# Split values as the stationary operand in a hybrid decoder layer on eight cores

## The chip, the cores and the metric

The kernel runs on the 8 cores of one Trainium2 chip, all with the same program and different tokens. The metric is the device time of the slowest core in microseconds (us). Engines are TensorE (PE, with PEld for its weight loads), VectorE (DVE), ScalarE (ACT), GpSimd (POOL) and SyncE (SP), which issues the DMAs.

## What is computed

A decoder layer over 2048 tokens of width 1024, in float32. Two token mixers read the same normalised input; mixer B is what the change is about.

```python
hn = rms_norm(h, attn_norm_gain)
qa, ka, va, qb, kb, vb = split(hn @ w_in)          # QK norm and partial rotary follow on q and k
oa = banded_attention(qa, ka, va, 127, sinks)      # mixer A: 8 query heads, 2 key heads, window 128
ob = dilated_attention(qb, kb, vb)                 # mixer B: 8 heads, patterns (128,1) (512,4) (2048,16)
h = h + concat(oa, ob) @ w_out
h = h + square(relu(rms_norm(h) @ w_up)) @ w_down
```

In both mixers the scores go through a softmax and the probabilities p are multiplied by the values: `o = sum(p * v) / sum(p)`. Heads have 64 dimensions.

## The kernel before

Each core holds 11 tiles of 128 tokens: 2 tiles of its own queries and 9 more with the keys that they see. The input projection runs in 57 chunks (one tile, 256 output columns), each in two halves of 12 matmuls. A float32 operand is split into two float32r parts, hi (a copy rounded by ScalarE) and lo (the rest, by a VectorE subtraction), and a product is hi*hi + hi*lo + lo*hi, three matmuls. Five chunks make keys and values of mixer A; then come four units (u = 0 to 3) of 13 chunks, each for two heads of B: 2 query chunks ("q", four heads of both mixers) and 11 key and value chunks ("kv_b").

Attention is cut in 32 items, 8 per unit: items 8u to 8u+3 of mixer A, 8u+4 to 8u+7 of mixer B. An A item has 3 or 4 key tiles, a B item 8, in blocks of up to 4. Its steps are

- score: TensorE makes scores in two alternating banks, VectorE adds the mask and takes the least (`least`, L1043);
- exp: ScalarE turns the row into probabilities and their sum (L773);
- turn_p: TensorE transposes a block of probabilities (L1097) into one of two banks of t_ps; ScalarE (L782, even turns) or VectorE (L1052, odd turns) copies it to probsT;
- values: TensorE multiplies the block with its values into one of two halves of o_ps (L1191), in plain float32, with probabilities stationary and 64 value columns moving; after the last block VectorE divides by the sum into mix (L1062, L1064).

The order of steps is one list made by `schedule()`. Every engine walks the same list and does its own part of each step, in order. `attention_beats` lays an item's blocks out in beats: a block's turn_p in one beat, its values two beats later. `spread` puts the beats of unit u-1's B items and unit u's A items between the halves of unit u's chunks. Unit 3's B items come after the last chunk (the tail), between the pieces of the output projection ("out", t, m), the residual ("h", t) and its transposes ("turn_h"). ("piece", w) is the splitting of a weight piece (L692 on ScalarE, L919 on VectorE), ("read", c) the reading of a chunk from proj_ps: ScalarE takes the queries or keys (L743), VectorE the values (L977), and TensorE may start chunk c + 2 only after both. ("norm", n) is three VectorE instructions (L1004 to L1008), then two small ones on ScalarE, then a chain on GpSimd (L842 to L867), after which ("turn_qk") transposes.

The values of B lie in v_b, two units' worth. After the mixers the MLP (from about 312 us) streams w_up and w_down.

Of the kernel before, what the change touches and what calls it, by code (L numbers as in the profile page):

```python
# [5 lines left out]
P = 128  # L6
F32 = mybir.dt.float32
F32R = mybir.dt.float32r
# [63 lines left out]
EARLY_BEATS = (4, 6, 8, 9)  # L72

# [124 lines left out]
def attention_beats(gis):  # L198
# [6 lines left out]
    beats += [[] for _ in range(len(blocks) + 2)]  # L205
    first = len(beats) - len(blocks) - 2
    for n, (gi, k) in enumerate(blocks):
# [8 lines left out]
        beats[first + n + 2].insert(0, ("values", gi, k))  # L216
    return beats
# [21 lines left out]
def schedule():  # L239
# [20 lines left out]
    for u in range(UNITS):  # L260
# [49 lines left out]
        for k in range(halves):  # L310
            c = CHUNKS_A + CHUNKS_U * u + k // 2
            steps += [("chunk", c, k % 2)] + [("read", c)] * (k % 2 and c >= LATE_READS) + g[k]
# [13 lines left out]
    for k, beat in enumerate(beats):  # L326
# [7 lines left out]
        if k == mixed + 2:  # L334
            tail += [out[0].pop(0), ("h", 0)]
        elif k > scored and len(out[1]) > 1:
            tail.append(out[1].pop(0))
    tail += out[1][:-3] + [("turn_h", 0, 0), out[1][-3], ("turn_m", 1, 2), out[1][-2], ("turn_h", 0, 1)]
    tail += out[1][-1:] + [("h", 1), ("up", 0), ("turn_h", 1, 0), ("turn_h", 1, 1), ("up", 1)]
    return steps + tail  # L340

# [6 lines left out]
def split_phase(nc, x, x_columns, positions, attn_gain, w_in, w_out, mlp_gain, w_up, w_down, head_consts, own_mask,  # L348
# [12 lines left out]
    with ExitStack() as ctx:  # L361
# [15 lines left out]
        with nc.sbuf_tensor("mlp_gain_row", [P, D], F32) as room:  # L377
            mlp_gain_row = room[:]
        kT_a = sb("kT_a", [P, KV_A, LOCAL_TILES * P], F32R)

        qT = sb("qT", [P, 4, 2, TOK], F32R)
        v_b = sb("v_b", [P, 2, TILES, P])
# [5 lines left out]
        pT = sb("probsT", [P, 2, BLOCKS * P])  # L388
# [15 lines left out]
        x_ss, x_var, x_ln, x_root, x_inv, x_tmp = (  # L404
            sb(f"x_{k}", [P, TILES]) for k in ("ss", "var", "ln", "root", "inv", "tmp"))
        g_ss, g_var, g_ln, g_root, g_inv, g_tmp = (sb(f"g_{k}", [P, NORMS, 8]) for k in
                                                   ("ss", "var", "ln", "root", "inv", "tmp"))
# [5 lines left out]
        x_ring.append(v_b[:, 1].rearrange("p t n -> p (t n)")[:, 0:D])  # L413
        dve_junk = v_b[:, 0].rearrange("p t n -> p (t n)")[:, 0:D]
        junk = pT[:].rearrange("p b n -> p (b n)")
        hg = (v_b[:, 0, 0:KT, :].rearrange("p t n -> p (t n)"), probs[0][:, 0:D])
# [27 lines left out]
        pv_done, den_done, o_read = sem("pv_done"), sem("den_done"), sem("o_read")  # L444
        out_done, own_landed, h_ready, hg_ready = sem("out_done"), sem("own_landed"), sem("h_ready"), sem("hg_ready")
# [11 lines left out]
        hi_seq = {s: k for k, s in enumerate(s for s in use if s[0] != "turn_p")}  # L457
# [210 lines left out]
        def _(act):  # L668
# [59 lines left out]
            def read_chunk(c):  # L728
# [10 lines left out]
                elif kind == "kv_b" and raw_slot("k_b", t) >= RAW_KA:  # L739
# [5 lines left out]
                                     scale=x_inv[:, t:t + 1]).then_inc(raw_out, 1)  # L745

# [29 lines left out]
            def turn_p(gi, k):  # L776
                tu = use["turn_p", gi, k]
                if tu % 2 == 0:
                    blocks = len(in_blocks(keys_of(gi))[k])
# [774 lines left out]
```

## Time and profile before

| | us |
|---|---|
| median of 3 runs (505.16 to 507.16) | 505.39 |
| the profiled execution | 506.17 |
| its span on the slowest core (cores: 501.3 to 504.4) | 504.4 |
| TensorE busy | 488.0 |
| VectorE busy | 309.3 |
| ScalarE busy | 244.9 |
| GpSimd busy | 130.3 |

The span goes from the first to the last instruction of the slowest core. TensorE's matmuls are pipelined and their ends are modelled, so its busy time counts overlaps as busy; distances between starts tell its pace. "Idle before" is an engine's idle time before an instruction, and "<-" names what released it.

### The profile page before, as it was taken

Reading aid. Unit: us, or ns where it says so; the run is one execution under the profiler, and the core shown is the slowest. Engines: PE = TensorE matmul, PEld = TensorE weight load, DVE = VectorE, ACT = ScalarE, POOL = GpSimd, SP = SyncE. Lnnn points to the kernel's source line nnn. Section 1 sums busy time; section 2 is a strip of 40 time slices with the busy share of each in tenths; the row PEclk is TensorE's granted clock in tenths of the full one; section 3 lists DMA queues with packets and bytes.
Section 4 is the critical chain, followed back from the end, with each engine's and each line's share of the span. In section 5 each row is a group of like instructions: output and inputs, shape, how many; then the busy total and the mean of one; then the engine's idle time right before and its main releaser. Section 6 shows DMA issues by size and latency. Waiting matters only on the chain. (4 is left out here: it accounts for less than half of the span.)

```text
span 504.4 us, 9447 instructions; the slowest of 8 cores (501.3 to 504.4 us)
## 1 busy us (share of the span) xinstructions
PE 488.0 (97%) x3601; PEld 462.3 (92%) x3601; DVE 309.3 (61%) x594; ACT 244.9 (49%) x461; POOL 130.3 (26%) x280
## 2 busy tenths in 40 slices
PE   6999798999999999999999999999999999999996
PEld 6989798999999999999998888999889998999885
DVE  3687766787349674488777557355555555555553
ACT  3566743645335543446464451554545445444540
POOL 0487947563434441334305100000000000000000
PEclk8999989999999999999999999999999999999999
DMA  6955921211003010032220520476665666655622
GB/s 117 301 182 193 284 101 66 84 43 43 1 2 122 6 43 1 1 111 100 84 84 1 140 71 1 160 221 193 188 192 175 188 188 188 187 175 200 179 75 83
DMA packets 17757, 60.23 MB, mean 119 GB/s; under 512 B 2224, under 2 KB 2480, under 8 KB 17712
## 3 DMA queue, kind: packets, MB, share of 16 engines
q1 hardware_dynamic: 17712, 59.63, 38.3%
q8 instruction: 29, 0.48, 0.4%
q14 instruction: 16, 0.13, 0.1%
HBM read 58.57 MB, written 1.05 MB: 118 GB/s over the span
## 5 line engine op out<-in xcount | busy, mean ns | idle before, releaser
L1138 PE MATMUL proj_ps<-w_hi,xT_hi 128*128 128x256 f32 x456 | 133.8, 294 | 1.9 <-DVE w_lo L919 1.2
L1140 PE MATMUL proj_ps<-w_hi,xT_lo 128*128 128x256 f32 x456 | 129.5, 284 | 0.0
L1139 PE MATMUL proj_ps<-w_lo,xT_hi 128*128 128x256 f32 x456 | 129.5, 284 | 0.0
L1357 DVE TENSOR_TENSOR w_lo<-w_stage,w_hi 128x1024 fp32r<-128x1024 f32 x60 | 73.5, 1226 | 31.3 <-ACT w_hi L1334 31.3
L1138 PEld LDWEIGHTS proj_ps<-w_hi,xT_hi 128*128 128x128 f32 x456 | 87.7, 192 | 3.0 <-DVE w_lo L919 1.6
L1139 PEld LDWEIGHTS proj_ps<-w_lo,xT_hi 128*128 128x128 f32 x456 | 87.8, 193 | 0.1
L1140 PEld LDWEIGHTS proj_ps<-w_hi,xT_lo 128*128 128x128 f32 x456 | 87.7, 192 | 0.0
L1334 ACT ACTIVATE w_hi<-w_stage 128x1024 fp32r<-128x1024 f32 x60 | 63.2, 1054 | 30.2 <-PE s_ps L1406 29.1
L1255 PE MATMUL up_ps<-xT_hi,w_hi 128*128 128x256 f32 (+1 forms) x272 | 76.6, 282 | 0.5 <-PEq L361 0.3
L1257 PE MATMUL up_ps<-xT_hi,w_lo 128*128 128x256 f32 (+1 forms) x272 | 76.5, 281 | 0.0
L1256 PE MATMUL up_ps<-xT_lo,w_hi 128*128 128x256 f32 (+1 forms) x272 | 76.5, 281 | 0.0
L1255 PEld LDWEIGHTS up_ps<-xT_hi,w_hi 128*128 128x128 f32 x272 | 51.8, 191 | 2.3 <-issue 1.0
L1256 PEld LDWEIGHTS up_ps<-xT_lo,w_hi 128*128 128x128 f32 x272 | 51.8, 190 | 1.2
L1257 PEld LDWEIGHTS up_ps<-xT_hi,w_lo 128*128 128x128 f32 x272 | 51.9, 191 | 0.0
L743 ACT ACTIVATE own_rows<-proj_ps,x_inv 128x128 f32<-128x128 f32 (+1 forms) x57 | 21.7, 381 | 52.8 <-PE proj_ps L1140 49.2
L1344 ACT ACTIVATE relu<-up_ps 128x256 f32<-128x256 f32 x32 | 12.3, 384 | 57.0 <-PE up_ps L1257 57.0
L1366 DVE CAST hidden_hi<-hidden 128x256 fp32r<-128x256 f32 x32 | 9.4, 294 | 49.8 <-ACT hidden L1346 49.8
L813 POOL TENSOR_TENSOR w_stage<-w_stage,attn_gains 128x1024 f32<-128x1024 f32 (+1 forms) x18 | 33.6, 1883 | 12.6 <-DMA w_stage<-w_in_in 12.6
L1097 PE MATMUL t_ps<-ident,probs 128*128 128x128 f32 x216 | 32.9, 275 | 3.8 <-DMA probs<-x_in 2.2
L842 POOL TENSOR_TENSOR g_tmp<-g_root 128x8 f32<-128x8 f32 (+2 forms) x18 | 4.5, 251 | 115.1 <-ACT g_root L752 115.0
L773 ACT ACTIVATE probs<-probs,neg_max 128x1024 f32<-128x1024 f32 (+2 forms) x32 | 29.0, 905 | 8.5 <-DVE neg_max L1043 8.5
L1191 PEld LDWEIGHTS up_ps<-v_b,probsT 128*128 128x128 f32 x256 | 31.8, 192 | 0.4
(144 smaller groups left out, 916.6 us busy)
## 6 DMA issues: line engine op xcount, KB each, us to landing
w_stage<-w_up_in SPq DMA_DIRECT2D x32, 512.0 KB, 3.4
w_stage<-w_down_in SPq DMA_DIRECT2D x32, 512.0 KB, 4.2
w_stage<-w_in_in SPq DMA_DIRECT2D x16, 512.0 KB, 4.8
w_stage<-w_out_in SPq DMA_DIRECT2D x8, 512.0 KB, 4.1
probs<-x_in SPq DMA_DIRECT2D x6, 512.0 KB, 9.5
mix<-x_in SPq DMA_DIRECT2D x4, 512.0 KB, 11.7
w_stage<-w_in_in SPq DMA_DIRECT2D x4, 256.0 KB, 8.4
v_b<-x_columns_in SPq DMA_DIRECT2D x2, 512.0 KB, 7.0
```

Source lines behind the costliest of these rows:

```text
L773: nc.scalar.activation(row, row, ACT.Exp, scale=-1.0, bias=neg_max[:, gi % PROBS, last:last + 1], accum_out=den[:, gi % DENS:gi % DENS + 1 ...
L813: nc.gpsimd.tensor_tensor(blocks, blocks, by, ALU.mult).then_inc(w_scaled, 1)
L1097: ins = nc.tensor.transpose(t_ps[:, tu % 2, k, :], rows[:, (first + k) * P:(first + k + 1) * P], ident[:])
L1138: nc.tensor.matmul(out, xT_hi[:, t, k, :], hi[:, :, k, :], start=(k == 0), stop=False)
L1139: nc.tensor.matmul(out, xT_hi[:, t, k, :], lo[:, :, k, :], start=False, stop=False)
L1140: ins = nc.tensor.matmul(out, xT_lo[:, t, k, :], hi[:, :, k, :], start=False, stop=(k == KT - 1))
L1191: ins = nc.tensor.matmul(o_ps[:, gi % 2, 0:HD], pT[:, p_slot[gi, k], b * P:(b + 1) * P], v, start=(k + b == 0), stop=(k == len(groups) - 1 ...
L1255: nc.tensor.matmul(out, w_hi[:, k, :], rows_hi[:, :, k, :], start=(k == 0), stop=False)
L1256: nc.tensor.matmul(out, w_hi[:, k, :], rows_lo[:, :, k, :], start=False, stop=False)
L1257: ins = nc.tensor.matmul(out, w_lo[:, k, :], rows_hi[:, :, k, :], start=False, stop=(k == KT - 1))
L1334: nc.scalar.activation(w_hi[:, (IN_PIECES + n) % SLOTS, :], stage[:, k % STAGES_2, :], ACT.Copy) \
L1357: nc.vector.tensor_tensor(w_lo[:, slot, :], stage[:, k % STAGES_2, :], w_hi[:, slot, :].bitcast(F32), ALU.subtract).then_inc(w_lo_done, 1)
```

## The change

Mixer B's products of probabilities and values are made another way; mixer A's stay.

- **Values.** v_b becomes float32r, a ring of 16 slots, each with hi and lo of a tile for both heads. In ("read", c) ScalarE copies hi from proj_ps after its keys, VectorE subtracts to get lo. `value_slots` gives each tile a slot; ScalarE waits for the last values step of the tile that held it. In one place per unit the read of a chunk moves behind a values step (`V_FREED`).
- **Probabilities.** A turned block of B is copied rounded by ScalarE (hi) and subtracted by VectorE (lo), always both.
- **Products.** For each key tile one matmul: the 128 stationary columns are (hi, lo) of the 64 value dimensions, the 256 moving columns are (hi, lo) of 128 queries. The output is turned: dimensions on partitions, queries in columns.
- **Back.** After the last block ScalarE copies the left half of the output, VectorE adds the right half to it (o_halves), and a new step ("back", gi), one beat later, multiplies it with two stacked identities (`both`), which sums the two 64-row halves and turns the result back; VectorE then divides as before.
- The tail gets one beat more. Squares, logarithms and rings that shared room with v_b and probsT are placed elsewhere.

```diff
@@ attention_beats
-    beats += [[] for _ in range(len(blocks) + 2)]
-    first = len(beats) - len(blocks) - 2
+    after = 2 + (item(gis[-1])[1] == "b")
+    beats += [[] for _ in range(len(blocks) + after)]
+    first = len(beats) - len(blocks) - after
...
+    for n, (gi, k) in enumerate(blocks):
+        if item(gi)[1] == "b" and k == len(in_blocks(keys_of(gi))) - 1:
+            beats[first + n + 3].insert(0, ("back", gi))
@@ schedule
-            steps += [("chunk", c, k % 2)] + [("read", c)] * (k % 2 and c >= LATE_READS) + g[k]
+            read = [("read", c)] * (k % 2 and c >= LATE_READS)
+            if u and k == V_FREED:
+                g[k][1:1] = read
+                assert g[k][0] == ("values", items(u - 1, "b")[1], 1)
+                read = []
+            steps += [("chunk", c, k % 2)] + read + g[k]
...
-        elif k > scored and len(out[1]) > 1:
+        elif k > scored and len(out[1]) > 3:
@@ scalar engine, read_chunk
+                if kind == "kv_b":
+                    slot, held = v_slots[u, t]
...
+                        act.wait_ge(pv_done, max(values_seq[v] for v in values_seq if item(v[1])[0:2] == (held[0], "b")
+                                                 and held[1] in keys_of(v[1])) + 1)
+                    nc.scalar.activation(v_b[:, slot, :, 0:HD], proj_ps[:, c % 2, P:2 * P].rearrange("p (e d) -> p e d", d=HD),
+                                         ACT.Copy, scale=x_inv[:, t:t + 1]).then_inc(v_hi_done, 1)
@@ scalar engine, turn_p and values
+                if split_p(gi):
                     act.wait_ge(t_done, tu + 1)
                     pT_free(act, gi, k)
+                    nc.scalar.activation(pT_b[:, p_slot[gi, k], 0, cols], turned, ACT.Copy).then_inc(t_hi_done, 1)
...
+                act.wait_ge(pv_done, values_seq["values", gi, k] + 1)
+
+                wait(act, o_back, back_seq["back", gi])
+                nc.scalar.activation(o_halves[:], o_ps[:, gi % 2, 0:P], ACT.Copy).then_inc(o_copied, 1)
@@ vector engine, read_chunk, turn_p, values, back
+                    dve.wait_ge(v_hi_done, TILES * u + t + 1)
+                    nc.vector.scalar_tensor_tensor(v_b[:, slot, :, HD:], proj_ps[:, c % 2, P:2 * P].rearrange("p (e d) -> p e d", d=HD),
+                                                   x_inv[:, t:t + 1], v_b[:, slot, :, 0:HD].bitcast(F32), ALU.mult,
+                                                   ALU.subtract).then_inc(v_out, 1)
...
+                    dve.wait_ge(t_hi_done, hi_seq["turn_p", gi, k] + 1)
+                    hi, lo = (pT_b[:, p_slot[gi, k], part, cols] for part in range(2))
+                    nc.vector.tensor_tensor(lo, turned, hi.bitcast(F32), ALU.subtract).then_inc(t_free[tu % 2], 1)
...
+                dve.wait_ge(o_copied, back_seq["back", gi] + 1)
+                nc.vector.tensor_tensor(o_halves[:], o_halves[:], o_ps[:, gi % 2, P:2 * P], ALU.add).then_inc(o_summed, 1)
+
+            def back(gi):
+                dve.wait_ge(o_back, back_seq["back", gi] + 1)
+                divide(gi, o_ps[:, gi % 2, 2 * P:2 * P + HD])
@@ tensor engine
-                    ins = nc.tensor.matmul(o_ps[:, gi % 2, 0:HD], pT[:, p_slot[gi, k], b * P:(b + 1) * P], v,
-                                           start=(k + b == 0), stop=(k == len(groups) - 1 and b == len(groups[k]) - 1))
+                    if group == "b":
+                        ins = nc.tensor.matmul(o_ps[:, gi % 2, 0:2 * P], v_b[:, v_slots[u, t][0], e, :], pT_b[:, p_slot[gi, k], :, cols],
+                                               start=begins, stop=ends)
...
+            def back(gi):
+
+                pe.wait_ge(o_summed, back_seq["back", gi] + 1)
+                nc.tensor.matmul(o_ps[:, gi % 2, 2 * P:2 * P + HD], o_halves[:], both[:], start=True, stop=True).then_inc(o_back, 1)
```

## Rows read from the trace of the kernel before

**Rows 1.** The page: its head, and the tensor engine's line of busy time.

```profile
span 504.4 us, 9447 instructions; the slowest of 8 cores (501.3 to 504.4 us)
...
PE 488.0 (97%) x3601; PEld 462.3 (92%) x3601; DVE 309.3 (61%) x594; ACT 244.9 (49%) x461; POOL 130.3 (26%) x280
```

**Rows 2.** Busy by stretch: length, PE, PEld, DVE, ACT, POOL, clock, DMA.

```profile
60.00:70.00 10.00, 6.93 (x46) 6.93 (x47) 4.43 (x9) 3.78 (x11) 8.42 (x9) 0.83 0.58 209
...
222.00:276.00 54.00, 53.98 (x445) 52.75 (x444) 41.51 (x97) 30.95 (x65) 16.73 (x45) 1.00 0.21 69
```

**Rows 3.** Waits of the tensor engine: us in total, times, longest.

```profile
PE t_ps L1150 <- POOL own_rows L867: 3.3, 1, 3.3
...
PE proj_ps L1213 <- DVE xT_lo L955: 0.4, 1, 0.4
```

**Rows 4.** Instructions that read v_b: the values' matmuls of mixer B.

```profile
L1191 PE MATMUL up_ps<-v_b,probsT x256: 217/275/275, 113.5 to 305.4; 128*128 128x64 f32 x128
```

**Rows 5.** Timeline, weight loads of one block: start, length, engine, line.

```profile
206.97 0.98 PEld L1191 LDWEIGHTS up_ps<-v_a,probsT 128*128 128x128 f32 x8
```

**Rows 6.** Timeline of a projection half, two neighbouring matmuls.

```profile
157.10 0.28 PE L1138 MATMUL proj_ps<-w_hi,xT_hi 128*128 128x256 f32 x1
157.22 0.28 PE L1139 MATMUL proj_ps<-w_lo,xT_hi 128*128 128x256 f32 x1
```

**Rows 7.** Timeline of unit 1 around chunk 24 and item 4.

```profile
115.30 0.60 ACT L782 ACTIVATE probsT<-t_ps 128x512 f32<-128x512 f32 x1
...
116.82 1.00 PE L1191 MATMUL up_ps<-v_b,probsT 128*128 128x64 f32 x8
...
117.07 0.69 DVE L1043 CUSTOM_DVE_ANT_0 probs<-s_ps,own_mask_rows 128x512 f32<-128x512 f32 x1
117.66 0.61 PE L1097 MATMUL t_ps<-ident,probs 128*128 128x128 f32 x4
...
117.87 0.35 ACT L743 ACTIVATE own_rows<-proj_ps,x_inv 128x128 f32<-128x128 f32 x1
118.01 1.23 DVE L919 TENSOR_TENSOR w_lo<-w_stage,w_hi 128x1024 fp32r<-128x1024 f32 x1 [0.23 <-ACT w_hi L692]
...
119.15 0.34 DVE L977 TENSOR_SCALAR v_b<-proj_ps,x_inv 128x128 f32<-128x128 f32 x1
...
119.41 0.68 DVE L1004 TENSOR_TENSOR squares<-own_rows 128x512 f32<-128x512 f32 x1
...
120.13 1.00 PE L1191 MATMUL up_ps<-v_b,probsT 128*128 128x64 f32 x8
...
120.93 0.16 DVE L1062 RECIPROCAL den_inv<-den 128x1 f32<-128x1 f32 x1
```

**Rows 8.** Groups by line: count, busy us, mean ns, idle before.

```profile
L743 ACT ACTIVATE own_rows<-proj_ps,x_inv 128x128 f32<-128x128 f32 (+1 forms) x57 | 21.7, 381 | 52.8 <-PE proj_ps L1140 49.2 <-POOL x_inv L826 3.2
...
L955 DVE TENSOR_TENSOR xT_lo<-t_ps,xT_hi 128x512 fp32r<-128x512 f32 (+2 forms) x20 | 12.4, 635 | 9.3 <-ACT xT_hi L726 9.2
...
L1064 DVE TENSOR_SCALAR mix<-up_ps,den_inv 128x64 f32<-128x64 f32 x32 | 9.1, 284 | 1.1
```

**Rows 9.** Timeline, the same place in units 2 and 3.

```profile
180.35 1.00 PE L1191 MATMUL up_ps<-v_b,probsT 128*128 128x64 f32 x8
...
181.56 0.15 DVE L1062 RECIPROCAL den_inv<-den 128x1 f32<-128x1 f32 x1
...
240.38 1.00 PE L1191 MATMUL up_ps<-v_b,probsT 128*128 128x64 f32 x8
...
241.02 0.16 DVE L1062 RECIPROCAL den_inv<-den 128x1 f32<-128x1 f32 x1
```

**Rows 10.** Timeline of unit 2, the second A item's values.

```profile
202.17 0.15 DVE L1062 RECIPROCAL den_inv<-den 128x1 f32<-128x1 f32 x1
202.27 0.78 PE L1191 MATMUL up_ps<-v_a,probsT 128*128 128x64 f32 x6
```

**Rows 11.** Timeline of the tail: out (1,4), out (0,7), turn_h (0,0).

```profile
292.16 0.48 PE L1213 MATMUL s_ps<-xT_hi 128*128 128x512 f32 x1
...
300.91 0.47 PE L1213 MATMUL proj_ps<-xT_hi 128*128 128x512 f32 x1 [0.38 <-DVE xT_lo L955]
...
306.94 0.60 PE L1097 MATMUL t_ps<-ident,v_b 128*128 128x128 f32 x4
```

## Prediction before the run

> **What bounds the kernel now.** I read the page's head, then busy time by stretch, the waits, TensorE's groups, and the order of instructions where the change works. The head gives TensorE 488.0 us of a 504.4 us span [rows 1]. That busy time is modelled and overlapping, so I go by start-to-start distances. In the last unit (222 to 276 us) TensorE has no visible idle time and VectorE is busy 41.51 of 54 us [rows 2]. The largest wait of TensorE is 3.3 us, for GpSimd, at about 60 us [rows 3]; in 60 to 70 us the mean granted clock is 0.83 [rows 2]. So from 80 us on the order on TensorE is the time: each column removed is a gain unless the other engines then arrive late.
>
> **TensorE: removed and added.** A B item has 8 key tiles in 2 blocks, so 16 items have 32 blocks and 128 products. The trace shows 256 pairs of load and matmul for them [rows 4]: each float32 product runs as two pairs. Eight pairs at 206.97 us take 0.98 us of loading, a load being 0.19: (0.98 - 0.19) / 7 = 0.113 each, 0.90 a block [rows 5]. From one block's first matmul at 116.82 to the next transpose at 117.66 us it is 0.84 [rows 7]. I take 0.87. A new product is one pair of 256 moving columns, split operands; the projection's pairs of that form start 0.12 us apart [rows 6], so 0.48 a block. Saved: 32 x 0.39 = 12.5 us (bounds 0.36 and 0.42: 11.5 and 13.4). Added: 16 "back" products, float32 with 64 columns, each two pairs of about 0.11: 3.5 us. Net on TensorE alone: -9.0 us.
>
> The Trainium skill ("FP8 and Floating Point Precision", TensorE Precision Notes) says true FP32 takes four passes through the array. Four times 64 columns are the 256 columns of the new product, so by that rule in array columns the exchange would save nothing, and the sum would be 3.5 us of back products; by the rows it is -9.0. The trace disagrees with that use of the rule: it shows two pairs, each 0.11 us apart.
>
> **ScalarE and VectorE: added.** Each value read (44) now takes ScalarE a second read beside the 0.38 us one, and VectorE waits for it; queued behind the first, I charge 0.27 us of delay (up to 0.38). VectorE's own read stays near 0.35. Each of the 32 turned blocks costs ScalarE a copy (0.60) and then VectorE a subtraction (0.64, like xT_lo), where one of the two copied it [rows 8, 7]: 16 more on each engine. Each item adds a ScalarE copy of 128x128 (0.38) and a VectorE add (0.35). The divide (0.16 + 0.28) moves behind the back product. Together VectorE gains about 16 x 0.6 + 16 x 0.35 = 15 us and ScalarE 44 x 0.3 + 16 x 0.6 + 16 x 0.35 = 28 us. Both fit in 200 us. What counts is where they are late. The DMA queue's order is unchanged, and GpSimd's work too.
>
> **The new wait.** Back stands one beat after the item's last values: TensorE has only a transposed block, a score piece and a projection half to do meanwhile. VectorE must reach the add through its own queue. In unit 1, item 4: the queue after chunk 24 is piece 11 (118.01), the value read (119.15), the norm, and then item 4's divide at 120.93 [rows 7]. That divide is where the add will stand. Ahead of it the queue gains one subtraction (the block at 115.30 was ScalarE's): 0.57 with overlap. So the add starts at 121.5, and back can start at 121.85 + 0.05 = 121.9. TensorE reached the end of chunk 25's first half at 120.13; with two blocks shortened it is there at 120.13 - 0.78 = 119.35. Stall: 2.5 us. Behind back on TensorE is everything else: values of item 5, the next transpose, the next chunk. Unit 2 has divide 181.56 and TensorE 180.35; there the block was VectorE's already: 181.56 + 0.40 - (180.35 - 0.78) = 2.4. Unit 3 has 241.02 and 240.38; the norm there follows the end of chunk 50, itself 0.39 earlier, and the value read adds 0.27: 241.02 - 0.39 + 0.27 + 0.40 = 241.3, against 239.6: 1.7 [rows 9]. Sum 6.6 us. If VectorE's queue gave way completely it would be 0; if nothing overlaps, 8.
>
> **A second wait.** The last B item of units 1 and 2 is now divided after back, and so after a norm. In unit 2 the values of the next A item but one start at 202.27, while VectorE leaves the norm at 202.17 [rows 10]. They need item 15 divided (o_ps has two halves): 202.17 + 0.27 + 0.45 + 0.05 = 202.94, TensorE is there at 202.27 + 0.22 = 202.5. So 0.45 twice, 0.9 (0 to 2).
>
> **The tail.** From 286 to 292 us no projection half stands between the beats. TensorE's beat would be transposes 0.36, score about 0.6, values 0.48 and half a back 0.11: 1.55. VectorE's would be 0.6 subtraction, 0.75 masking, and half of add and divide 0.4: 1.75. ScalarE's exponential also stands ahead of the copy for back 28. Following the order with these durations, back 28 waits 0.8, out (1,4) 0.4 for the last masking (it starts about 292.4, before 292.16), back 29 0.3, out (0,7) 0.9 for the split of turn_m (its wait was 0.38 [rows 3, 11]) and back 31 0.3 behind residual and piece 28. So turn_h comes at about 306.8 against 306.94 [rows 11]: the ideal gain of 8 x 0.39 - 4 x 0.22 = 2.2 us is given back with 2.1 us of new stall. Bounds: 0.5 and 4.
>
> **The start.** In unit 0 ScalarE gets 11 more reads. The wait of 3.3 us is GpSimd's own chain, and TensorE is ahead of it, which covers five of them (1.4 us); uncovered they would cost that. The first masking and exponentials come some 0.3 later; the last keys' norm too: 0.6 together (0 to 1.5).
>
> **Sum.** -9.0 + 6.6 + 0.9 + 2.1 + 0.6 = +1.2 us. The profiled execution took 506.17 us (span 504.4, 1.8 around it), 0.8 above the median of 505.39. Applied to the median: **506.6 us**.
>
> **Rivals.**
> (a) The engines keep up: VectorE's queue absorbs most of it, for instance because the norm or piece ahead of the add starts earlier than now. The stalls sum to 10.2; half of them gone gives 505.4 - 9.0 + 5.1 = 501.5, nearly all gone 498. For it: VectorE is busy only 77% even in unit 3 [rows 2], and the gain on TensorE is certain. Against: at these three places its queue runs almost without a gap up to the divide [rows 7]. It decides once the stalls sum to less than 9.0 - 2.5 = 6.5 us, that is once a unit's is near 1 us. Chance 0.24, ends on the faster side.
> (b) The clock falls at the new stalls. After the 3.3 us wait the stretch of 60 to 70 us ran at a mean grant of 0.83 [rows 2, 3]: 10 us x 0.17 / 0.5 = 3.4 us at 1.2 instead of 2.4 GHz, worth 1.7 us. Stalls of 2.5 us are near that length. Each core that falls at two or three of them loses 3.4 to 5.1 us, and the slowest core is the time: 510 to 511.7. Against: shorter waits, as 0.4 us, brought no fall. Chance 0.15.
> The Trainium skill ("TensorE: Matmul & The Clock Gate", Part 1) has an idle TensorE fall to half clock after an idle window; the row at 60 to 70 us agrees with the fall.
> (c) More places stall than I followed (value reads late for a chunk, the subtraction late for its values, in unit 3 with its extra pieces): 0.5 to 1 us a unit more, 508.5 to 510. Chance 0.15.
> The forecast, stalls and gain about equal, 503 to 508: 0.46.
>
> **Range and chances.** The 0.46 case is the core; reaching to (a) at its half and to (b) at its low end gives 500.5 to 511, with about 0.2 outside. Half a per cent is 2.5 us: within 502.9 to 507.9 is "no change", about what a measurement of this kernel can tell. Slower than that: (b), (c) nearly whole and a little of the forecast, 0.31. Faster: (a) and a little, 0.25. Same: 0.44.
>
> **What would show it.** On TensorE the B values as 128 pairs 0.12 us apart, and 32 pairs for back; a wait of TensorE for the sum of halves at item 4, 12 and 20, of 1.5 to 2.5 us each, the largest in the list of waits; small ones in the tail, and for the mix divide in units 1 and 2; granted clock 1.00 from 80 us on. Wrong would be: those waits under 1 us (then faster), pairs of the new form over 0.15 us apart or a clock below 1.00 in the units (then slower), or VectorE's subtraction much above 0.65.

## The result, and the profile after

The changed kernel takes 510.83 us (median of three executions, 510.34 to 511.66), the kernel before beside it 505.63. The ratio is 1.0102, 95% interval 1.0083 to 1.0121: slower by 1.0%. In some executions the cores of one die are held at a lower clock whatever the kernel (one of the changed kernel took 559.0 us); those are left out of every time given here.

The page of after (slowest core, number 3; head and busy time) answers to [rows 1].

```profile
span 509.9 us, 9400 instructions; the slowest of 8 cores (504.0 to 509.9 us)
...
PE 485.9 (95%) x3505; PEld 455.9 (89%) x3505; DVE 324.7 (64%) x627; ACT 267.5 (52%) x537; POOL 130.1 (26%) x280
```

TensorE issues 96 pairs fewer and is busy 2.1 us less, VectorE gains 15.4 and ScalarE 22.6 us of work, and the span grows by 5.5 us. TensorE works 95% of it, where it was 97%: time went into waits. The instructions of the new products and of back (count; ns shortest, median, longest; first and last start) answer to [rows 4]:

```profile
L1282 PE MATMUL up_ps<-probsT,v_b x128: 277/283/415, 114.4 to 310.2; 128*128 128x256 f32 x128
...
L1293 PE MATMUL up_ps<-both_halves,o_halves x32: 218/273/324, 122.5 to 312.0; 128*128 128x64 f32 x32
```

TensorE's waits on core 3 (us in total, times, longest), against [rows 3]:

```profile
PE up_ps L1293 <- DVE o_halves L1151: 5.5, 5, 1.7
...
PE up_ps L1286 <- issue: 0.8, 2, 0.4
...
PE proj_ps L1313 <- DVE xT_lo L1026: 0.8, 1, 0.8
```

The wait of back for the sum of the halves is the largest of all. All eight cores show it, with 5.4 or 5.5 us. Now unit 1 in order of time, on core 7, whose clock stayed at full speed (start, length, engine, line; in brackets the idle time ahead and what ended it). It answers to [rows 7]; core 7 runs some 3 us ahead of the core shown there.

```profile
115.25 1.22 DVE L990 TENSOR_TENSOR w_lo<-w_stage,w_hi 128x1024 fp32r<-128x1024 f32 x1
...
115.35 0.29 ACT L854 ACTIVATE o_halves<-up_ps 128x128 f32<-128x128 f32 x1
...
116.39 0.35 DVE L1038 SCALAR_TENSOR_TENSOR v_b<-proj_ps,x_inv,v_b 128x128 fp32r<-128x128 f32 x1
...
116.52 0.28 PE L1230 MATMUL proj_ps<-w_hi,xT_lo 128*128 128x256 f32 x1
116.65 0.68 DVE L1079 TENSOR_TENSOR squares<-own_rows 128x512 f32<-128x512 f32 x1
...
118.09 0.17 DVE L1083 TENSOR_SCALAR g_var<-g_ss 128x8 f32<-128x8 f32 x1
118.17 0.28 DVE L1151 TENSOR_TENSOR o_halves<-o_halves,up_ps 128x128 f32<-128x128 f32 x1
...
118.51 0.43 PE L1293 MATMUL up_ps<-both_halves,o_halves 128*128 128x64 f32 x2 [1.71 <-DVE o_halves L1151]
```

ScalarE's copy of its half began at 115.35, and the sum could have begun at its end, 115.64. VectorE was in the piece, then the value read, then the 1.6 us of the norm. TensorE's last product started at 116.52, the next was due at 116.64: back is 1.87 us late. The queue is the one that the prediction drew, with 2.5 us. Units 2 and 3 answer to [rows 9]; in unit 3 VectorE also splits q between the norm and the sum:

```profile
180.07 0.43 PE L1293 MATMUL up_ps<-both_halves,o_halves 128*128 128x64 f32 x2 [1.71 <-DVE o_halves L1151]
...
238.64 1.72 DVE L1090 TENSOR_TENSOR qT<-t_ps,qT 64x256 fp32r<-64x256 f32 x4
240.39 0.29 DVE L1151 TENSOR_TENSOR o_halves<-o_halves,up_ps 128x128 f32<-128x128 f32 x1
...
240.73 0.43 PE L1293 MATMUL up_ps<-both_halves,o_halves 128*128 128x64 f32 x2 [1.50 <-DVE o_halves L1151]
```

Nine of the twelve back products of units 1 to 3 wait for nothing. The one of item 5 (core 7) and its neighbours:

```profile
123.87 0.28 PE L1230 MATMUL proj_ps<-w_hi,xT_lo 128*128 128x256 f32 x1
123.99 0.33 PE L1293 MATMUL up_ps<-both_halves,o_halves 128*128 128x64 f32 x2
124.14 0.72 PE L1282 MATMUL up_ps<-probsT,v_b 128*128 128x256 f32 x4
124.70 0.60 PE L1187 MATMUL t_ps<-ident,probs 128*128 128x128 f32 x4
```

It starts 0.12 behind the projection's last matmul, as any step does; the values follow 0.15 later and take 0.56, where a block that stands behind no back product takes 0.48 (121.65 to 122.13). So such a back product costs TensorE 0.23 us.

The second wait, core 7 again, unit 1; [rows 10] show the same place in unit 2:

```profile
139.12 0.17 DVE L1083 TENSOR_SCALAR g_var<-g_ss 128x8 f32<-128x8 f32 x1
...
139.39 0.28 DVE L1141 TENSOR_SCALAR mix<-up_ps,den_inv 128x64 f32<-128x64 f32 x1
...
139.78 0.85 PE L1286 MATMUL up_ps<-v_a,probs_room 128*128 128x64 f32 x6 [0.42 <-issue]
...
139.79 0.73 ACT L832 ACTIVATE probs<-probs,neg_max 128x513 f32<-128x513 f32 x1 [1.22 <-DVE mix L1141]
...
140.66 0.66 PE L1187 MATMUL t_ps<-ident,probs 128*128 128x128 f32 x4
```

The divide of the last B item (139.39) stands behind the norm, and two instructions wait for it: the A values, as forecast, and ScalarE's exponential of the last A item, which I had not seen: the ring of sums has four columns (`DENS`), so the exponential of an item waits for the divide of the item four before. The transposes of that item wait for it in turn.

In the tail (core 7), out (1,4), out (0,7) and turn_h (0,0) start at 294.27, 300.67 and 306.50, against 292.16, 300.91 and 306.94 of [rows 11]; only out (0,7) waits visibly, 0.78 us. Core by core at full clock, the tail from the last chunk on takes as long as before, within 0.1 us.

**The clock.** Busy time by stretch on core 0, whose back product starts at 119.35 us, then 110 to 128 us on core 7 (length, PE, PEld, DVE, ACT, POOL, clock, DMA share, GB/s), as in [rows 2]:

```profile
118.00:120.00 2.00, 0.65 (x5) 0.65 (x6) 1.93 (x6) 0.42 (x2) 0.20 (x1) 0.96 0.76 252
120.00:122.00 2.00, 2.00 (x11) 2.00 (x11) 0.93 (x4) 0.53 (x2) 1.67 (x5) 0.50 0.03 10
122.00:124.00 2.00, 2.00 (x14) 2.00 (x13) 1.29 (x4) 1.20 (x3) 1.76 (x6) 0.68 0.00 0
124.00:128.00 4.00, 4.00 (x36) 4.00 (x36) 1.78 (x5) 1.54 (x5) 4.00 (x4) 1.00 0.00 0
```

```profile
110.00:128.00 18.00, 16.18 (x134) 15.80 (x133) 12.57 (x34) 10.64 (x26) 8.47 (x15) 1.00 0.09 31
```

On core 0 the clock falls from 2.4 to 1.2 GHz half a us after the stall of 1.9 us has ended and stands there for about 3.4 us: 0.04, 0.50 and 0.32 of two us each are 1.7 us lost. In the profiled execution five of the eight cores (0, 1, 2, 3, 5) have this fall; in that of the kernel before none has.

To keep clock and waits apart below, each core's span times its mean granted clock is called its span at full clock, and the rest the clock's part, both averaged over the eight cores of every execution used. Kernels before on the three chips had 499.9, 499.9 and 500.3 at full clock.

```
kernel                   median  ratio to before [95%]       at full clock  clock's part
before                   505.4   1                           499.9          2.6
after                    510.83  1.0102 [1.0083, 1.0121]     503.4          3.5
norm_later               510.28  1.0093 [1.0074, 1.0113]     503.4          3.5
norms_later              504.86  0.9983 [0.9972, 0.9994]     498.9          2.6
back_later               507.57  (one execution)             501.2          2.9
products_in_float32      518.72  1.0263 [1.0243, 1.0283]     511.6          3.2
before_norms_later       505.44  (two executions)            499.9          2.3
norm_early_in_unit_1     507.14  1.0033 [1.0009, 1.0057]     499.9          3.4
norm_later_weigh_later   506.53  1.0012 [0.9991, 1.0033]     500.5          2.6
back_rounded             503.14  0.9939 [0.9918, 0.9959]     497.2          2.6
norms_later_float32*     513.05  1.0125 [1.0105, 1.0145]     507.2          2.4
after_dens5*             510.70  1.0083 [1.0066, 1.0101]     503.2          3.5
rounded_tail*            504.02  0.9952 [0.9937, 0.9967]     497.5          3.0
rounded_all_later*       505.95  0.9994 [0.9985, 1.0004]     498.5          3.5
* on the chip whose kernel before has 500.3: take 0.4 off to compare
```

So 3.5 of the 5.2 us between the medians are waits and work at full clock. The clock's part grew by 0.9 on the mean core and by about 2 on the slowest (3.3 to 3.8 before, by chip, and 5.6 after), and the slowest is the time.

### The profile page after: what moved, and what is told of

Same layout as the page of the kernel before. It is cut to its first block and busy times, and to the rows that moved or that the text cites. A ratio compares the mean times of both kernels' runs of the same rounds, so it can differ in the third digit from the quotient of the medians.

```text
span 509.9 us, 9400 instructions; the slowest of 8 cores (504.0 to 509.9 us)
## 1 busy us (share of the span) xinstructions
PE 485.9 (95%) x3505; PEld 455.9 (89%) x3505; DVE 324.7 (64%) x627; ACT 267.5 (52%) x537; POOL 130.1 (26%) x280
## 5 line engine op out<-in xcount | busy, mean ns | idle before, releaser
L1038 DVE SCALAR_TENSOR_TENSOR v_b<-proj_ps,x_inv,v_b 128x128 fp32r<-128x128 f32 x44 | 15.4, 350 | 24.1 <-ACT v_b L803 23.7
```

## Experiments

### norm_later: is the norm what makes back wait?

```diff
-        norms = {..., 18 if u == 0 else 13: ("k_b", u, 0), 21 + (u + 1 == UNITS): ("k_b", u, 4)}
+        norms = {..., 18 if u == 0 else 17: ("k_b", u, 0), 21 + (u + 1 == UNITS): ("k_b", u, 4)}
```

> In units 1 to 3 the norm of the first k_b group (DVE, L1079 to L1083, 1.4 us) moves four half-chunks later, so that it no longer stands between the split of the last probabilities and the addition (L1151) of the first B item. Nothing else changes. Theory A (the wait before the first back product of each unit is DVE's norm ahead of the addition): the three waits of the trace after (1.7 us each of visible idle, 1.9 with the matmul tail) vanish or fall under 0.5, worth 4 to 6 us: 505.5 to 507.5 us against the changed kernel's 511.3; the wait for the divide behind the second norm stays. With it (theory B, the clock falls that the trace shows at 110 to 128 us on five cores come from that wait): the 110:128 stretch stands at 1.00 on all cores and the slowest core gets another 1.7 us, 504 to 506. Rival: the addition is late for another reason (ACT's copy or the queue of DVE), or the norm delays the next items' splits in its new place: 509.5 to 511.5.

Measured: 510.28 us, and at full clock the same 503.4 as after: no gain. TensorE's waits on its slowest core (3):

```profile
PE up_ps L1286 <- issue: 3.5, 2, 2.2
...
PE up_ps L1293 <- DVE o_halves L1151: 2.3, 6, 1.1
```

The waits of back fell from 5.5 to 2.3 us; in units 1 and 2 only 0.2 of 1.7 is left. (In unit 3 the split of q still stands ahead and leaves 1.1 of 1.5 us; the rest are small ones of that unit and the tail.) But the A values now wait 2.2 us in unit 1 and 1.3 in unit 2, where it was 0.4. The reason is in the timeline of VectorE on core 3:

```profile
139.53 1.60 DVE L1079 TENSOR_TENSOR squares<-own_rows 128x512 f32<-128x512 f32 x1
...
141.16 0.69 DVE L1081 TENSOR_REDUCE g_ss<-squares 128x8 f32<-128x512 f32 x1
141.88 1.03 DVE L1083 TENSOR_SCALAR g_var<-g_ss 128x8 f32<-128x8 f32 x1
...
143.00 0.28 DVE L1141 TENSOR_SCALAR mix<-up_ps,den_inv 128x64 f32<-128x64 f32 x1
```

The squares take 1.60 us instead of 0.68, the last step 1.03 instead of 0.17, and the divide behind them comes 1.8 us late. GpSimd at that time:

```profile
136.82 6.05 POOL L884 TENSOR_TENSOR w_stage<-w_stage,attn_gains 128x1024 f32<-128x1024 f32 x3
```

With its first norm later, GpSimd came later to the three weighings, and these now lie over the second norm, which the changed kernel keeps apart from them. Of the expectation, the waits of back came out as said (but for unit 3's), and no core falls at 110 to 128 us; the time was that of the rival, which had named a late split where it was a late divide.

### norm_later_weigh_later: is it the collision?

```diff
-            for k, at in enumerate((18, 19, 20)):
+            for k, at in enumerate((23, 24, 25) if u else (18, 19, 20)):
                 g[at].append(("weigh", 8 + 4 * u + k))
```

> The kernel norm_later (510.5 us) with POOL's three weighings of the next unit's weights in units 1 and 2 moved from half-chunks 18 to 20 to 23 to 25, behind the second norm. Theory A (in norm_later the second norm on DVE ran while POOL weighed: its squares took 1.60 us where 0.68 is usual and its last step 1.03 where 0.17 is, and so the divide behind it came late and PE waited 2.2 us at the A values in units 1 and 2): with POOL idle there the norm takes its usual 1.55 us, the waits at the A values fall to 0.4 or less, 3 to 5 us less: 505.5 to 507.5. Rival (the divide is late because the whole chain is, not because of POOL): 509 to 511.

Measured: 506.53 us, 3.8 less. VectorE on core 5, the same two instructions:

```profile
135.59 0.68 DVE L1079 TENSOR_TENSOR squares<-own_rows 128x512 f32<-128x512 f32 x1
...
137.03 0.17 DVE L1083 TENSOR_SCALAR g_var<-g_ss 128x8 f32<-128x8 f32 x1
...
137.69 0.85 PE L1286 MATMUL up_ps<-v_a,probs_room 128*128 128x64 f32 x6 [0.42 <-issue]
```

Durations and the wait of 0.42 are those of after. The collision is shown. The Trainium skill ("SBUF — State Buffer", Who interferes with whom) has an instruction of VectorE with two inputs from SBUF contend with one of GpSimd that reads SBUF, and the squares are such an instruction; the trace agrees with 1.60 against 0.68 us. At full clock this kernel is 2.9 us below after: 1.5 in each of units 1 and 2 and 0.4 in unit 3, less a new wait of 0.2, are 3.2 us of visible idle time that had cost 2.9.

### norms_later: the second norm too

```diff
-  18 if u == 0 else 17: ("k_b", u, 0), 21 + (u + 1 == UNITS): ("k_b", u, 4)}
+  18 if u == 0 else 17: ("k_b", u, 0), 21 if u == 0 else 23 - (u + 1 == UNITS): ("k_b", u, 4)}
```

> The kernel norm_later, and in units 1 and 2 also the norm of the second k_b group moves from half-chunk 21 to 23, behind the divide of the last B item. Theory A: the wait of the A values (L1286) for that divide and the wait of the exponential of the fourth A item for the same divide vanish, worth 0.7 to 1.1 us in each of the two units: 1.5 to 2.2 us below norm_later, 503.5 to 506. Rival: those waits are set by the length of back product, addition and divide themselves and not by the norm: within 0.5 us of norm_later.

Measured: 504.86 us, the ratio's interval just below 1. The waits at the A values are gone from the list; the weighings are back in their old place, now ahead of the norm and not over it. Against norm_later_weigh_later it is 1.7 us less at full clock: the second wait, two times 0.8 (the moved weighings, the other difference of the two kernels, are taken to cost nothing; no run moves them alone). (The 5.4 us against norm_later are this and the collision, so the expected step of 1.5 to 2.2 was exceeded for a reason that it did not name.)

### before_norms_later: would the old kernel gain as well?

The same two moves in the kernel before.

> The kernel before the change with the two norms of the k_b groups moved as in norms_later (half-chunk 13 to 17 in units 1 to 3, 21 to 23 in units 1 and 2), and nothing else. Theory (the old place of the norms cost the kernel before nothing, since PE showed no wait behind them there; the gain of norms_later over the changed kernel is a repair of the change's own waits): within 0.5% of the kernel before, 504 to 507 us. Rival (the norms were in the way before, too, and norms_later gains for a reason that has nothing to do with the change): 499 to 502 us.

Measured: 505.38 and 505.49 us beside 505.3 for the kernel before on that chip; 499.9 at full clock, as before. Two executions give no interval, but 6 us are ruled out. The norms cost nothing before the change; in norms_later their move repairs what the change brought about.

### norm_early_in_unit_1: one wait alone, and the clock

```diff
-  18 if u == 0 else 17: ("k_b", u, 0)
+  18 if u == 0 else 13 if u == 1 else 17: ("k_b", u, 0)
```

> The kernel norms_later (504.9 us) with the first k_b norm back at half-chunk 13 in unit 1 alone, so that one wait of 1.7 us before the back product returns, and it alone. Theory A (the wait, and a span at half clock that follows it on most cores, as the five of eight cores at 110 to 128 us in the trace of the changed kernel): spans of the cores 1.9 longer and 1.6 more on the cores with the fall, 3 to 4 us on the slowest: 507.5 to 509. Rival (the falls at 110 to 128 have another cause, the wait costs only itself): 506.3 to 507, and no fall at 110 to 128 on any core, or one in norms_later as well.

Measured: 507.14 us, 2.3 more than norms_later: 1.0 at full clock, and the clock's part grows by 0.8 on the mean core and by 1.3 on the slowest. On core 3 back starts at 120.62 us after its wait; the stretches behind it, then 110 to 128 us on core 1:

```profile
120.00:122.00 2.00, 1.38 (x8) 1.38 (x9) 1.93 (x8) 0.42 (x2) 0.75 (x4) 0.77 0.56 213
122.00:124.00 2.00, 2.00 (x11) 2.00 (x10) 0.82 (x2) 1.21 (x2) 1.77 (x4) 0.50 0.00 0
124.00:126.00 2.00, 2.00 (x17) 2.00 (x16) 0.70 (x4) 0.51 (x2) 1.84 (x7) 0.88 0.00 0
```

```profile
110.00:128.00 18.00, 16.19 (x134) 15.81 (x133) 13.22 (x34) 10.24 (x25) 7.78 (x16) 1.00 0.09 30
```

With the wait, two of eight cores fall here (3 and 6); in after it was five; in norms_later, before_norms_later and back_later, which lack it, none. In norm_later, whose 2.2 us wait lies at 141 to 143 us, four cores have the fall in 128 to 160 instead. Over all eight executions the clock's part grows by 0.8, half of the 1.7 that a fall costs, so about half of the cores fall (an estimate). Both theories had a part wrong: the wait costs 1.0 and not 1.9, and the fall does come, but not on most cores.

Other traces show the same elsewhere. In after_dens5, below, four cores fall at 110 to 128, and one (core 1) falls behind the wait of 1.72 us in unit 2, with a grant of 0.66 and 0.50 in 182 to 184 and 184 to 186 us. In products_in_float32, with waits of 1.26, no core falls in unit 1 and three do in unit 2.

### back_later: the other way to remove the wait

```diff
-            beats[first + n + 3].insert(0, ("back", gi))
+            if item(gi)[0] + 1 < UNITS and item(gi + 1)[1] == "b":
+                beats[first + n + 4].insert(1, ("back", gi))
+            else:
+                beats[first + n + 3].insert(0, ("back", gi))
```

> The norms stay where the change has them; in units 0 to 2 the back product of each B item that is followed by another B item is issued one beat later, after the next item's second values. Theory A (PE waits only because its in-order queue reaches the back product before DVE's addition; nothing else needs it so early): the three long waits before the first back product vanish as in norm_later, 505 to 508 us. Rival: the next items are then held by the late divide (the product of the item after next waits for it, and the exponential four items on), so the wait only moves: 509.5 to 512.

Measured: 507.57 us in one execution, 501.2 at full clock, 2.2 below after. Its waits on core 7:

```profile
PE up_ps L1289 <- DVE v_b L1041: 1.2, 1, 1.2
PE up_ps L1285 <- DVE v_b L1041: 1.0, 2, 0.5
```

Back itself waits 0.5 us in all. Some of the wait has moved to the next values, behind the same queue of VectorE: 2.2 us are won at full clock, where moving the norm won 2.9 (norm_later_weigh_later). One execution is thin evidence for the 2.2; the moved waits stand in the trace.

### products_in_float32 and norms_later_float32: the swap alone

```diff
-  nc.tensor.matmul(o_ps[:, gi % 2, 0:2 * P], v_b[:, v_slots[u, t][0], e, :], pT_b[:, p_slot[gi, k], :, cols], ...)
+  nc.tensor.matmul(o_ps[:, gi % 2, 0:HD], pT_b[:, p_slot[gi, k], 0, cols].bitcast(F32),
+                   v_b[:, v_slots[u, t][0], e, 0:HD].bitcast(F32), ...)
```

ScalarE's copy and VectorE's addition read the 64 columns twice, so that they cost what they did. The two kernels are for time alone: they leave out the low halves, and back turns a block that already stands the right way round, so the output is not the layer's.

> The changed kernel with everything of the change kept (splits, copies, additions, back products) except the B products themselves: each of the 128 is again a plain float32 product, probabilities (high halves) stationary and 64 value columns (high halves) moving; what the low halves would add is left out of the output. Theory A (the swap of the products is worth 0.39 us for a block of four, 12.5 us in all, and half of it or more shows since TensorE bounds the kernel): 518 to 524 us. Rival (TensorE's float32 products were largely hidden behind waits, or the low-precision products are not faster where they stand): 511 to 515 us.

> The kernel norms_later (504.9 us) with its 128 B products as plain float32 products again, as in products_in_float32; what the low halves add is left out of the output. It prices the swap without long waits around it. Theory A (what the intervals between the starts say: 6.9 us against 4.4 for the 32 products of a unit, 0.86 against 0.55 for a block of four): 10 us more, 513.5 to 516. Rival (my prediction's 0.39 for a block, from one block at its best): 12.5 us more, 516.5 to 518.

Measured: 518.72 and 513.05 us. At full clock 8.2 more than after, and 8.0 more than norms_later (507.2, less 0.4 for the chip, against 498.9). The first lies in its range, which asked for half of 12.5 us or more. Neither expectation of the second held: 8.0 is below both. Summed over the start-to-start distances of unit 1, a block of four takes 0.86 us in float32 and 0.55 in the new form (6.89 and 4.40 us for eight blocks), 9.9 us in all. The float32 kernel gets some back, because TensorE comes later and waits less: its waits of back sum to 0.7 us where norms_later has 2.3.

The same kernel gives the other half of the balance. It has everything that the change adds (splits, copies, additions, back products, norms out of the way) and TensorE's products as before, and takes 6.9 us more at full clock than the kernel before on its chip (507.2 against 500.3). Of these, by the traces, 0.6 are lost up to chunk 24, 1.8 in the tail, and 4.5 between: 12 back products at about 0.22 (2.6), a wait of 0.7 for the sum in unit 3, other visible waits of 0.5, and smaller delays.

### back_rounded: what a back product costs

In norms_later (core 1), TensorE around the back product of item 6, and around a block without one:

```profile
129.36 0.29 DVE L1151 TENSOR_TENSOR o_halves<-o_halves,up_ps 128x128 f32<-128x128 f32 x1 [0.75 <-ACT o_halves L854]
129.48 0.28 PE L1230 MATMUL proj_ps<-w_hi,xT_lo 128*128 128x256 f32 x1
129.71 0.43 PE L1293 MATMUL up_ps<-both_halves,o_halves 128*128 128x64 f32 x2
...
129.95 0.71 PE L1282 MATMUL up_ps<-probsT,v_b 128*128 128x256 f32 x4
...
130.50 0.49 PE L1187 MATMUL t_ps<-ident,probs 128*128 128x128 f32 x3
...
132.63 0.28 PE L1230 MATMUL proj_ps<-w_hi,xT_lo 128*128 128x256 f32 x1
132.75 0.64 PE L1282 MATMUL up_ps<-probsT,v_b 128*128 128x256 f32 x4
133.23 0.49 PE L1187 MATMUL t_ps<-ident,probs 128*128 128x128 f32 x3
```

Without back: 0.12 to the values and 0.48 for them. With it: 0.23 + 0.24 + 0.55. At this place back costs 0.42 us, not 0.22; 0.11 lies ahead of it, and the addition ends at 129.65, just before it starts. The expectation below takes 0.42 for all sixteen. The same trace does not bear that out: the second and the fourth of each unit have 0.12 ahead and 0.14 to 0.17 behind, as in after, where it was 0.23 in all. The 0.42 stands only where the addition ends as TensorE arrives, and its 0.11 and 0.1 more are a small wait.

```diff
-        o_halves = sb("o_halves", [P, P])
-        both = sb("both_halves", [P, HD])
+        o_halves = sb("o_halves", [P, P], F32R)
+        both = sb("both_halves", [P, HD], F32R)
```

> The kernel norms_later (504.9 us) with the summed halves and the matrix of the back product stored in the reduced float32 form, so that each of the 16 back products is one load and one matmul, where it was a pair; the values lose the low bits that this drops. Theory A (by the starts of the trace of norms_later a back product costs TensorE 0.42 us, 0.11 before it, 0.24 in it and 0.07 in the products behind it, where I had summed 0.22, and this is what the change's gain on TensorE lacks): 3 to 4.5 us less, 500.5 to 502. Rival (the 0.42 is the switch from one kind of product to another or the wait for the addition, whatever the form of the product): under 1.5 us less, 503.5 to 505.

Measured: 503.14 us, 1.7 less, and step by step along the trace 0.11 for each back product up to chunk 50. That is one of its two pairs and nothing else: at item 6 the 0.11 ahead stays, and the 0.07 in the values behind it stays everywhere. The true value lies between the two theories, near the second. This is the fastest version of all, at the price of the low bits of the sums; ratio 0.9939.

### after_dens5: the exponential's part of the second wait

```diff
-DENS = 4
+DENS = 5
```

> The changed kernel (511.3 us) with five columns of sums in place of four, so that the exponential of the last A item in units 1 and 2 no longer waits for the division of the last B item. Theory A (the late exponential, 139.79 where it was 138.11 us, makes the turn of that item's probabilities late, and this is part of the 1.1 us a unit that the second wait costs): 0.5 to 1.5 us less in all, 509.8 to 510.8. Rival (the A values' own wait for the same division sets the time, the exponential only goes along): within 0.4 us of the changed kernel.

Measured: 510.70 us, within the noise of both theories; the trace decides. Beside after, both on cores without a fall in the stretch, the distance of the two kernels changes at chunk 29 from 1.22 to 0.97 us and at chunk 42 from 0.98 to 0.72, and hardly anywhere else before the tail: 0.25 us a unit. That is 0.5 of the 1.7 us of the second wait; the A values' own 0.42 stays, 0.8 in both units. The other 0.4 are not traced.

### rounded_tail and rounded_all_later: can the rest be had?

```diff
# in back_rounded; rounded_tail
+            if gi == items(UNITS - 1, "b")[0]:
+                beats[first + n + 4].insert(1, ("back", gi))
# rounded_all_later: the first three B items of units 0 to 2 too
```

> The kernel back_rounded (503.2 us) with the first back product of the last unit one beat later, behind the next item's values. Theory A (TensorE has no other work in hand at that point and waited 0.4 us visible, 0.5 to 0.8 with the matmul tail): 0.3 to 0.8 us less, 502.3 to 502.9. Rival (the next wait, 0.8 us at the output projection for the split of the last turned rows, takes the time back): within 0.2 of back_rounded.

> rounded_tail, and in units 0 to 2 every back product that another B item follows is one beat later too. Theory A (each back product still costs 0.1 us ahead of it, since the addition ends only as TensorE arrives; with a beat between them that goes): 9 times 0.1, 0.9 us less than rounded_tail, 501.4 to 502.2. Rival (the late divisions and ACT's copies that now wait for the back product give it back): 502.2 to 503.5.

Measured: 504.02 and 505.95 us; at full clock, less 0.4 for the chip, 497.1 and 498.1 against 497.2. For rounded_tail the rival was right: the time comes back. For rounded_all_later both theories were too low: it loses 1.0 us at full clock. Core 3 of rounded_all_later has these waits:

```profile
PE up_ps L1289 <- DVE v_b L1041: 1.4, 1, 1.4
...
PE up_ps L1285 <- issue: 1.3, 3, 0.6
...
PE s_ps L1316 <- DVE neg_max L1121: 0.9, 1, 0.9
```

The first two are values of A and B; by their place they wait for divisions that now come later in VectorE's queue, which was not tried apart; the third is out (1,4) in the tail, where back's wait was; rounded_tail has the third too. At these steps back_rounded shows 0.2 us at the most. Behind the first wait, at 257 us in unit 3, four of the eight cores fall to 1.2 GHz (core 1: a grant of 0.51 in 260 to 262 us), and the clock's part rises to 3.5. The gap ahead of back did go in units 1 to 3, as the theory had it.

## Why the prediction was right and wrong

The forecast called a small loss, with the waits of back as its mechanism, and these are there. The ratio of 1.0102 on the 505.39 us that it started from is 510.5: inside the range, near its upper end, and 3.9 above the 506.6. It lies outside the 502.9 to 507.9 that the forecast called no change (chance 0.44), on the slower side (0.31). The sum was formed like this. The measured column goes from kernel to kernel at full clock, so that its rows add up to the whole:

```
term                          predicted     measured, at full clock
the swap, with tail's stalls  -12.5 + 2.1   -8.0  (norms_later - norms_later_float32)
back products and start       +3.5 + 0.6    +6.9  (norms_later_float32 - before)
waits of back                 +6.6          +2.9  (after - norm_later_weigh_later)
second wait                   +0.9          +1.7  (norm_later_weigh_later - norms_later)
sum                           +1.2          +3.5
the clock                     not in it     +0.9 on the mean core, about +2 on the slowest
```

The first two rows hold small waits too, of which 1.1 us are what is left of unit 3's wait.

**TensorE: removed and added (-9.0).** This step failed, and by most: with tail and start it was -6.3, and norms_later, with nearly all the waits gone, is only 1.0 us below before (the first two rows, up to rounding). The term that was mis-sized is the saving of 0.39 for a block. It came from 0.87 and 0.48, the latter the new pairs at their best. Summed over all 32 blocks in the traces, a block takes 0.84 us before and 0.54 after: 0.30 saved, 9.7 us and not 12.5. A new block at its best takes 0.48, one behind a back product 0.56. Of these 9.7 us a part is waited away, since a TensorE that comes earlier waits longer: the swap brings 8.0. The other term, back at 0.22, was sized rightly: nine of the twelve in units 1 to 3 of after cost 0.2. What the change adds is 6.9 all the same and not 4.1, by waits and delays around the new steps, which the sum put at nothing outside the places that it named, and by the tail, where four back products cost 1.8 and not 0.9. That the exchange would save nothing, as a price in array columns has it, is refuted by the 8.0 us.

**The new wait (+6.6).** Place, order of the queue and cause were right in all three units, and the list of waits has it first. The stall of 2.5 was 1.87 us in unit 1. Counted from ScalarE's read of chunk 24 (117.87 before, 114.85 after), TensorE arrived 0.3 later than worked out and the addition began 0.3 earlier: VectorE's queue was 0.26 later than before (squares 1.80 behind the read, were 1.54), where I had added 0.57. In unit 3 it was not the norm alone, but the split of q too. Back is late by 1.87, 1.87 and 1.66 us in the three units, 5.4 against 6.6; the 2.9 of the table is what moving the norm gives back, and leaves unit 3's 1.1. And a us of stall can cost less than a us of time: in norm_early_in_unit_1 1.5 us more of idle time cost 1.0.

**A second wait (+0.9).** Right in place, 0.42 visible where 0.45 was worked out, but it costs 0.8 a unit: the exponential (0.25) was missed, and about 0.2 are not traced.

**The tail (0) and the start (+0.6).** As predicted: the tail is within 0.1 of before, and 0.6 us are lost between chunks 13 and 24. Out (0,7) waits 0.78 (0.9), back 28 waits 0.35 (0.8), out (1,4) shows no wait (0.4).

**ScalarE and VectorE.** Predicted +28 and +15, measured +22.6 and +15.4. VectorE's subtraction takes 0.69 (0.64).

**Rivals.** (a) did not happen: the engines kept up only once the norms had been moved. (b), which had 0.15, is the part of the miss that the full clock does not hold, about 2 of the 3.9 us: five cores fell behind the first stall, and the clock below 1.00 in a unit was among the signs of being wrong. But there was one fall a core and not two or three, and in the profiled execution of after only in unit 1; in that of after_dens5, which has the same stalls, one core fell in unit 2. (c) is true in a small way: the exponential, and the delays of the second row.

So +1.2 and +3.5 lie as near as they do because two errors have opposite signs: 5.3 us on TensorE's gain with tail and start (-6.3 against -1.0), 2.9 on the two waits (7.5 against 4.6). That the time fell inside the range owes something to this luck. The condition for (a), stalls of less than 6.5 us, was wrong as well: with the named ones nearly gone, the gain is 1.0.

## What to carry to other kernels

A product that reads the result of another engine's last step and returns to it (TensorE, ScalarE, VectorE, TensorE, VectorE) belongs where nothing long stands ahead of its middle steps: look along the queues of the other two engines between its producer and itself, and move what has slack (here a norm that nothing needs for another 30 us), not the product. Then look at what the moved work now lies beside: here GpSimd's weighing doubled the norm's 1.6 us. And count the gain of shorter products by the distance from step to step over a whole unit, not by one pair at its best; the price of a new step likewise: read at one place, a back product came to 0.42 us, and at most places it is 0.22.

## What the hardware showed that was not expected

- VectorE's squares (two inputs in SBUF) took 1.60 us instead of 0.68, and its 128x8 tensor_scalar 1.03 instead of 0.17, while GpSimd multiplied 128x1024 tiles (6.05 us for three, 5.61 when alone). The reduction between them took its usual 0.69. Which engine waits for which instruction of the other was not tried further.
- After a stall of 1.9 us at 117 us the granted clock fell to 1.2 GHz for about 3.4 us on five of eight cores in one kernel and on two of eight in another. After the same stall at 178 us it fell on none in one kernel and on one of eight in another (after_dens5), and after stalls of 1.3 visible us on none in unit 1 and three in unit 2 (products_in_float32). The Trainium skill ("TensorE: Matmul & The Clock Gate", Part 1) has TensorE lose its full clock after idle time; the rows agree that falls stand behind waits. What tells the cores and the places apart is open. With (b) left at this, the 2 us of the slowest core are seen in the records and not shown by a run that holds the clock.
- A float32 back product of 64 columns and one of the reduced form differ by one pair, 0.11 us (back_rounded).
